# Tail of a delta rule spread over GpSimd, a split norm and an early half projection, with four adaLN pairs moved behind it

### What is the reference?

```python
def step(s, xs):                                   # one chunk of the prompt; a sample is one chunk
    u_b, w_c, qk_c, qd_c, kd_c, dec_c = xs
    u = u_b - jnp.einsum('nhck,nhkv->nhcv', w_c, s)
    o = jnp.einsum('nhck,nhkv->nhcv', qd_c, s) + jnp.einsum('nhij,nhjv->nhiv', qk_c, u)
    s = s * dec_c[..., None, None] + jnp.einsum('nhck,nhcv->nhkv', kd_c, u)
    return s, o
...
o = rms_norm(o, o_gain) * jax.nn.silu(z)
out_a = o.reshape(n, length, H_A * DV_A)
...
out_b = b_gate * causal_dwconv(bx_ext, conv_b_w)
y = jnp.concatenate([out_a, out_b], axis=-1) @ w_out
...
x = x + g1 * y
h = rms_norm(x, norm2) * (1 + sc2) + sh2
x = x + g2 * hier_moe(h, ...)
```

### What was edited?

GpSimd multiplies the sample states by their decay and makes the masked updates, in two buffers. The norm of the delta rule's outputs runs in two parts: chunk 0 and the samples, then chunk 1; the product with gain and gate comes before the norm's factor. The last level of the solve leaves out an unused step. The first three chunks of the output projection begin with their convolution half, ahead of the concatenated outputs. Four of the twelve adaLN pairs of this stage run in the second norm and the router, where they stand in for `keep_warm`; their weights are loaded behind the first two twins of expert weights.

```diff
-        ue = arena[0:NS, AT_AT + 2048:AT_AT + 3072].rearrange("p (b v) -> p b v", b=NB)
+        ue = [arena[0:NS, x:x + D].rearrange("p (b v) -> p b v", b=NB) for x in (AT_AT, GAM_AT)]
...
+        NORM_COLS = {"early": [(0, P), (NP_, NS)], "late": [(P, P)]}
+        last_decay = sc8[:, 0, 0:4]
...
+                if s == 64:
+                    fills(M, ("kS", 2), ("dve", ("r", 2)))
+                    makes(M, "dve", ("r", 2))
                 for t in ts:
                     fills(M, ("XPt", s, t), ("dve", ("xt", s, t)))
-                    fills(M, ("XP", s, t), ("dve", ("xi", s, t)))
-                    makes(M, "dve", ("xt", s, t), ("xi", s, t))
+                    makes(M, "dve", ("xt", s, t))
+                    if not last_level(s, t):
+                        fills(M, ("XP", s, t), ("dve", ("xi", s, t)))
+                        makes(M, "dve", ("xi", s, t))
...
             def sample_states(h):
-                makes(M, "dve", ("ue", h))
                 for j in range(2):
                     fills(M, ("ds", h, j), ("dve", ("ds", h, j)))
                     makes(M, "dve", ("ds", h, j))
 
+            def norm_of(part):
+                fills(M, ("nss", part), ("act", ("ns", part)))
+                makes(M, "act", ("ns", part))
+                makes(M, "dve", ("nr", part))
+
+            makes(M, "dve", ("egl",))
             solve(0)
-            from_state(2)
-            fill()
-            outputs(0)
-            prompt_state(0)
             solve(2)
-            fill()
-            from_state(1)
-            outputs(2)
-            fill()
+            fills(M, ("s", 0), ("dve", ("s", 0)))
+            makes(M, "dve", ("s", 0))
+            fills(M, ("o", 0), ("dve", ("ct", 0)))
+            fills(M, ("o", 2), ("dve", ("o", 2)))
+            makes(M, "dve", ("o", 2))
+            makes(M, "act", ("osq", 0), ("osq", 2))
+            fills(M, ("kS", 1), ("dve", ("r", 1)))
+            makes(M, "dve", ("r", 1), ("ct", 0), ("ct", 2))
+            sample_states(0)
             solve(1)
-            sample_states(0)
-            fill()
-            outputs(1)
-            prompt_state(1)
-            makes(M, "act", ("osq",))
+            norm_of("early")
             sample_states(1)
-            fill()
-            fills(M, ("l2ss", 2), ("act", ("l2s", 2)))
-            makes(M, "act", ("l2s", 2))
-            makes(M, "dve", ("l2r", 2))
+            fills(M, ("o", 1), ("dve", ("ct", 1)))
+            makes(M, "act", ("osq", 1))
+            makes(M, "dve", ("ct", 1))
+            for i in range(2):
+                fills(M, ("nb", "early", i), ("dve", ("on", i)))
+                makes(M, "dve", ("on", i))
+            norm_of("late")
             sample_states(2)
-            fill()
-            for h_ in range(H):
-                fills(M, ("l2bc", 8 + h_), ("dve", ("on", h_)))
-                makes(M, "dve", ("on", h_))
             sample_states(3)
-            fill(len(rest_units))
-            makes(M, "dve", ("cat",))
+            while done["unit"] <= len(rest_units):
+                fill()
+            align_out()
+            fills(M, ("oh", 0), ("dve", ("xo0", 0)))
+            fills(M, ("nb", "late"), ("dve", ("cat",)))
+            fills(M, ("s", 1), ("dve", ("s", 1)))
+            makes(M, "dve", ("cat",), ("s", 1))
+            for m in range(1, EARLY_OUT):
+                fills(M, ("oh", m), ("dve", ("xo0", m)))
...
+        MID_PAIRS = ada_pairs(0, 20, 24) + ada_pairs(1, 4, 8)
+        REST_PAIRS = ada_pairs(0, HEAD_UNITS, 20) + ada_pairs(1, 0, 4)
+        EARLY_OUT = 3
...
+                for m in range(EARLY_OUT, C):
+                    tile_of["oh", m] = place()
+                tiles(("row", *MID_PAIRS[0]), 1)
+                tiles("norm02", 1)
+                tiles(("turn", *MID_PAIRS[0]), 1)
+                tiles("nbc02", 1)
+                tiles(("row", *MID_PAIRS[1]), 1)
+                tiles("lg0", 1)
+                tiles(("turn", *MID_PAIRS[1]), 1)
+                tiles("rt0", 1)
+                tiles("ht0", 6)
+                tiles(("row", *MID_PAIRS[2]), 1)
+                tiles("rk0", 1)
+                tiles(("turn", *MID_PAIRS[2]), 1)
+                tiles(("row", *MID_PAIRS[3]), 1)
+                tiles(("turn", *MID_PAIRS[3]), 1)
...
-                    after(sp, "dve", ("cat",))
+                    after(sp, "dve", ("s", 1))
...
+                    for m, a in REST_PAIRS:
+                        for u in (a, a + 1):
+                            load(ada_unit(m, u), wide(I["w_ada"][m], 256 * u))
                     for u in range(4):
                         load(unit_of["out0"] + u, wide(I["w_out_even"][0], 256 * u))
+                    load_experts(0, 0, 2)
+                    for m, a in MID_PAIRS:
+                        for u in (a, a + 1):
+                            load(ada_unit(m, u), wide(I["w_ada"][m], 256 * u))
...
-                load_experts(l)
+                load_experts(l, 0 if l else 2, 3 * PAIRS)
+                load_more(l)
...
+            after(pool, "act", ("eG", 2))
+            full(pool, tile_of["kq",])
+            for h in range(H):
+                last_rows = eG[:, h, NP_ + LS - 1:T:LS]
+                result("pool", ("dec", h), pool.tensor_tensor(
+                    states[:, :, h, :], states[:, :, h, :], last_rows.unsqueeze(2).to_broadcast([P, NB, P]), ALU.mult))
+            after(pool, "act", ("u", 2))
+            for h in range(H):
+                if h >= 2:
+                    full(pool, tile_of["ds", h - 2, 1])
+                result("pool", ("ue", h), pool.tensor_tensor(
+                    ue[h % 2], uu[0:NS, 2, h, :].unsqueeze(1).to_broadcast([NS, NB, P]),
+                    K("batch_rows", NS).unsqueeze(2).to_broadcast([NS, NB, P]), ALU.mult))
...
-                    project_chunk(f"out{l}", m, tile_of[f"out{l}"] + m, rhs)
+                    if l == 0 and m < EARLY_OUT:
+                        out_half(m, 0, rhs)
+                    else:
+                        project_chunk(f"out{l}", m, out_tile(l, m), rhs)
                 k = tile_of[f"norm{l}2"]
-                claim(pe, tile_of[f"ht{l}"])
-                keep_warm(tile_of[f"ht{l}"], 3)
+                if l == 0:
+                    ada_step("row", *MID_PAIRS[0])
+                else:
+                    claim(pe, tile_of[f"ht{l}"])
+                    keep_warm(tile_of[f"ht{l}"], 3)
                 claim(pe, k)
                 after(pe, "dve", ("acc", f"{l}2", C - 1))
                 filled(token_squares(B(k), C - 1, True, True), k)
-                keep_warm(tile_of[f"ht{l}"], 1)
+                if l == 0:
+                    ada_step("turn", *MID_PAIRS[0])
+                else:
+                    keep_warm(tile_of[f"ht{l}"], 1)
+
+            def out_half(m, half, rhs):
+
+                k = out_tile(0, m)
+                u = unit_of["out0"] + m // 2
+                if half:
+                    need_unit(pe, u)
+                    claim(pe, k)
+                for c in range(4 * half, 4 * half + 4):
+                    ins = pe.matmul(B(k)[:, 0:T], slot(u)[:, c, P * (m % 2):P * (m % 2) + P], rhs(c),
+                                    start=(half == 1 and c == 4), stop=(half == 0 and c == 3))
+                if not half:
+                    filled(ins, k)
...
-                after(pe, "dve", f"rt{l}")
-                keep_warm(tile_of[f"rt{l}"], 2)
+                if l == 0:
+                    ada_step("row", *MID_PAIRS[2])
+                else:
+                    after(pe, "dve", f"rt{l}")
+                    keep_warm(tile_of[f"rt{l}"], 2)
...
-                keep_warm(tile_of[f"rt{l}"], 3)
+                if l == 0:
+                    ada_step("turn", *MID_PAIRS[2])
+                    ada_step("row", *MID_PAIRS[3])
+                    ada_step("turn", *MID_PAIRS[3])
+                else:
+                    keep_warm(tile_of[f"rt{l}"], 3)
...
+                    elif what == "nss":
+                        after(pe, "act", ("osq", 1 if i[0] == "late" else 2))
+                        claim(pe, k)
+                        for h in range(H):
+                            for a, n in NORM_COLS[i[0]]:
+                                ins = pe.matmul(B(k)[CG * h:CG * h + CG, a:a + n], K("one").to_broadcast([P, CG]),
+                                                squares(2, h)[:, a:a + n], start=True, stop=True, skip_group_check=True)
+                        filled(ins, k)
+                    elif what == "nb":
+                        after(pe, "dve", ("nr", i[0]))
+                        claim(pe, k)
+                        n0 = 0
+                        for h in range(H) if i[0] == "late" else range(2 * i[1], 2 * i[1] + 2):
+                            for a, n in NORM_COLS[i[0]]:
+                                ins = pe.matmul(B(k)[:, n0:n0 + n], K("ident")[:, CG * h:CG * h + 1].to_broadcast([P, P]),
```

(137 more changed lines are left out.)

92 lines of the change are left out of this document (57 added, 35 removed).

### What does the profiler show before the change?

One profiled execution on the slowest core, in us unless ns is written; L12 is line 12 of the kernel. 1 busy time (PEld: TensorE's weight loads), 2 busy tenths in 40 slices (PEclk: granted clock), 3 DMA queues, 4 the chain that ended last, 5 costly groups with the idle time before them and its releaser, 6 DMA issues. The chain is left out here.

```text
span 1192.1 us, 16916 instructions
## 1 busy us (share of the span) xinstructions
PE 1061.6 (89%) x7014; PEld 689.7 (58%) x7014; DVE 410.4 (34%) x955; ACT 295.2 (25%) x580; POOL 97.4 (8%) x142
## 2 busy tenths in 40 slices
PE   2799999898799999999976999888899999999975
PEld 1599777775466444444425999555476444444424
DVE  0667443444426112111125432544426211111115
ACT  0564310121014111111112543544314111111104
POOL 0302000100101000000022000200001000000020
PEclk9689999998799999999996999999999999999997
DMA  9966321599463899999995444798781799999972
GB/s 279 351 235 181 102 72 49 172 293 325 158 261 137 333 420 421 420 420 421 421 382 175 139 163 142 255 324 305 236 346 37 307 420 420 422 421 419 420 282 62
DMA packets 129696, 332.22 MB, mean 279 GB/s; under 512 B 12270, under 2 KB 96270, under 8 KB 102982
## 3 DMA queue, kind: packets, MB, share of 16 engines
q1 hardware_dynamic: 115652, 304.87, 67.7%
q0 software_dynamic: 9152, 22.93, 5.7%
q10 hardware_dynamic: 4802, 3.18, 1.1%
HBM read 319.86 MB, written 26.42 MB: 290 GB/s over the span
## 5 line engine op out<-in xcount | busy, mean ns | idle before, releaser
L1648 PE MATMUL bank<-arena 128*64 128x512 f32 x768 | 232.2, 603 | 12.9 <-DMA ring<-in_w_exp_up_dram 9.5
L1648 PEld LDWEIGHTS bank<-arena 128*64 128x64 f32 x768 | 73.8, 139 | 122.5 <-issue 122.5
L1648 PE MATMUL bank<-ring,arena 128*64 128x512 f32 x256 | 119.4, 622 | 8.7 <-DMA arena<-in_w_exp_up_dram 8.7
L1944 ACT ACTIVATE arena<-bank 128x512 f32<-128x512 f32 (+7 forms) x159 | 78.6, 525 | 193.2 <-PE bank L1194 48.8
L1670 PE MATMUL bank<-ring,scratch 128*64 128x512 f32 x512 | 120.6, 614 | 1.3 <-issue 1.3
L1192 PE MATMUL bank<-hTh,wh 128*128 128x320 f32 x304 | 97.5, 321 | 10.3 <-DVE hTl L2366 9.5
L2315 DVE SCALAR_TENSOR_TENSOR scratch<-scratch,gslot,bank 128x256 f32<-128x256 f32 x32 | 21.7, 678 | 237.9 <-ACT scratch L2181 237.9
L1228 PE MATMUL bank<-hT,ring 128*128 128x320 f32 x352 | 98.0, 435 | 0.6 <-issue 0.6
L1193 PE MATMUL bank<-hTl,wh 128*128 128x320 f32 x304 | 96.4, 317 | 0.0
L1194 PE MATMUL bank<-hTh,wl 128*128 128x320 f32 x304 | 96.3, 317 | 0.0
L1228 PEld LDWEIGHTS bank<-hT,ring 128*128 128x128 f32 x352 | 65.9, 190 | 27.5 <-issue 1.3
(11 more groups left out here) (338 smaller groups left out, 1469.2 us busy)
## 6 DMA issues: line engine op xcount, KB each, us to landing
ring<-in_w_exp_down_dram SPq DMA_DIRECT2D x64, 1024.0 KB, 18.6
arena<-in_w_exp_gate_dram SPq DMA_DIRECT2D x48, 1024.0 KB, 15.9
arena<-in_w_exp_up_dram SPq DMA_DIRECT2D x48, 1024.0 KB, 18.0
ring<-in_w_ada_dram SPq DMA_DIRECT2D x44, 1024.0 KB, 9.1
ring<-in_w_exp_gate_dram SPq DMA_DIRECT2D x16, 1024.0 KB, 16.4
ring<-in_w_exp_up_dram SPq DMA_DIRECT2D x16, 1024.0 KB, 18.2
ring<-in_w_in_even_dram SPq DMA_DIRECT2D x14, 1024.0 KB, 9.7
ring<-in_w_qkv_odd_dram SPq DMA_DIRECT2D x8, 1024.0 KB, 13.3
```

Source lines behind the costliest of these rows:

```text
L1648: ins = pe.matmul(bank[GU_BANKS[h]][SLOTS * w:SLOTS * w + SLOTS, :].rearrange("p (w f) -> p w f", w=2), hg[:, q % 2, c, s0:s0 + SLOTS], we ...
L1944: return act.activation(dst, src, ACT.Copy)
```

### How fast was the old version?

| | |
|---|---|
| time, median of 3 runs | 1195.19 us (1193.98 to 1197.56) |
| profiled execution | 1194.3 us, span 1192.1 us |
| busy: TensorE, its weight loads | 1061.6 us (89%), 689.7 us (58%) |
| busy: VectorE, ScalarE, GpSimd | 410.4 us (34%), 295.2 us (25%), 97.4 us (8%) |
| GB/s in the slices 10 to 14 of 40 (268 to 417 us) | 325, 158, 261, 137, 333 |
| GB/s in the slices 15 to 20 (417 to 596 us, experts of layer 0) | 420, 421, 420, 420, 421, 421 |
| mean granted TensorE clock | 0.949 |

### What was predicted before the run?

The prediction took turn-taking between VectorE and TensorE at the delta rule's end as the bound. Concatenation 27 us earlier, 5 credited for half chunks and 4 charged for pairs put the experts 28 us sooner: 1167 us, range 1155 to 1184.

### What happened to the run time?

The edit saved 1.1% of the run time.

The changed kernel takes 1181.25 us (median of 4 runs, 1180.58 to 1183.70) against 1196.38 us for the kernel before, run beside it: a ratio of 0.9885, 95% interval 0.9863 to 0.9906. That is faster by 13.7 us by the ratio and by 15.1 by the medians. The forecast was 1167 us, 28 us faster, so about half of it came. The profiled execution took 1181.86 us with a span of 1180.0 us; source lines of this kernel lie higher than those of the kernel before.

A forecast was written before the change was run, and what follows sets the result against it.

The forecast's parts named there:

- VectorE and TensorE hand one another work in turn: Delta rule's end: mask and decay products on VectorE hold up TensorE; moving them to GpSimd helps bring concatenation 27 us earlier.
- The decay can be done before the solves: Delta rule: GpSimd's decays, an estimated 2.2 us per 1,024 columns, can run early; last solve some 6 us sooner.
- I charge 4 us: Norm and router: four moved adaLN pairs cost about 12 us in gaps dummy products filled; 4 us charged.
- 3/16 of 37.0 us, of which I credit 5: Output projection: three half chunks move ahead of the concatenation, 6.9 us of work, of which 5 us are credited.
- What follows shifts with them: Behind the experts' start, 28 us sooner: everything later shifts equally, if the expert weights are there in time.
- the strongest way to a slower kernel: Expert stage: weights queue behind adaLN weights, four buffers empty, about 20 us, about 1200 us in all; slower given 0.08.

### Why the kernel became faster, and by half of what was forecast

**Main cause.** The change gained 14 to 15 us (1181.25 against 1196.38), and the gain hangs on the four masked updates of the sample states moving to GpSimd. With the decays kept on VectorE ahead of the solves, the kernel took 1172.64 us with the masked updates on GpSimd and 1195.15 us with them on VectorE, the time of the kernel before (1193.72 us beside these two). In VectorE's list they stand between TensorE's products: TensorE waited 11.6 us for four of them, its granted clock was 0.57 from 275 to 300 us, and it needed 56.9 us from the solve of the prompt's chunk 0 to the projection instead of 28.6. Without this part the rest gained nothing that shows: with masks and decays on VectorE, the split norm, the half chunks and the moved pairs, all kept, left the time at a ratio of 1.0015 (0.9990 to 1.0039). What the split norm and the half chunks add beside GpSimd's masks is not shown, as no run with these masks on GpSimd leaves them out; nor is it shown that an earlier place in VectorE's own list would not have done.

**The forecast's sum.** For the first expert product of layer 0 it was 27 us from the earlier concatenation, plus 5 from the half chunks, less 4 for the pairs: 28. The traces show 23.4 + 4.5 - 9.7, which makes 18.2 (18.3 read directly), and of these 12.1 were left at the end. So 3.6 us were missing at the concatenation, 0.5 in the projection, 5.7 in norm and router, and 6.2 behind.

**"VectorE and TensorE hand one another work in turn": right.** That was the reason given for the long tail, and taking the masks out of the turn removed it. The concatenated outputs were ready at 295.6 us; 292 was forecast.

**"The decay can be done before the solves" on GpSimd: the step that failed.** The forecast priced GpSimd's products by their own length (an estimated 2.2 us each, measured 2.04) and, as they stand early, put their cost to the others at nothing. They cost VectorE 5.8 us while they ran (7.93 us for five operations of the convolution that take 2.14 in the kernel before), in front of the solves, and with the half clock behind it the solve of chunk 0 came 7.2 us later than without them: it started 31.4 us after the products of keys and queries with the sample states, and 24.2 us after them both with GpSimd's decays cut from 1,024 columns to one and with full decays on VectorE. The last solve, forecast 6 us sooner, came 3.0 us sooner (274.4 against 277.4). In the total, full decays on VectorE gave 1172.64 us (8.6 us less than the changed kernel by the medians, 5.6 by the ratios to the kernel before; runs from 1165.92 to 1177.49), and the one-column decays, which leave most of the decay out, 1168.35 us (13 us less). The size in the total is known no better than that.

In these two the first expert product came at 356.4 and 357.0 us, 28 us before that of the kernel before. That this is the forecast's number is in part luck: the concatenation came 2 to 3 us earlier than forecast (289.4 and 290.1 us), norm and router took 34.5 us instead of the forecast's 32.8, and 4.0 us of the gain are a spell of half clock in the router that did not come there, for a reason that no run shows.

The Trainium skill, page "SBUF — State Buffer", section "Who interferes with whom", says that VectorE and GpSimd share a pair of SBUF ports as an exclusive lock, and that a VectorE instruction with two SBUF inputs contends with a GpSimd instruction that reads SBUF, while one with at most one SBUF input outside the two-port modes does not. This trace agrees: four VectorE operations with two SBUF inputs took 4.25 and 2.16 us for the two pairs, about one for each of GpSimd's products of 2.04 us, instead of 1.19 and 0.56, and later reciprocals of one SBUF input took 1.35 us for two beside GpSimd and 1.36 without. The first operation held up (1.52 us instead of 0.39) multiplies a single SBUF tensor by factors, one per partition; in which mode it ran is not shown.

**"I charge 4 us" for the pairs in norm and router: right at full clock, and the clock was not full.** Norm and router took 38.5 us instead of 28.8. With the moved pairs and a granted clock of 1.00 throughout, in the two runs with the masks on VectorE, they took 32.8 us, 4.0 more than without pairs: the charge. The other 5.7 us are the two spells of half clock, at 0.53 from 332.7 to 336.2 us and at 0.52 from 353 to 363 us: with the first alone it was 34.5 us, so the second cost 4.0. The forecast reckoned with weight passes of 1.93 us at full clock; here they took 3.52 and 2.96. Why the clock fell is open, as the same pairs ran at full clock elsewhere. The order costs 1.8 us: with the step that frees the third pair's bank moved ahead of the router's maxima, norm and router took 32.7 us instead of 34.5, each with the first spell alone, and the kernel 1176.07 us. The pairs' move as a whole gained nothing: with the pairs back in the tail, norm and router took 28.8 us again, the tail 10.4 us more, and the kernel 1180.34 us, the changed kernel's time.

**"3/16 of 37.0 us, of which I credit 5" for the half chunks: right in the number, by luck.** The projection's main run took 32.5 us instead of 37.0. About 2.2 us of that (an estimate, 8 of 128 products) are the first half chunk, which ran ahead of it at 291.57 us in 2.40 us of TensorE's own time and filled no wait. The other two half chunks open the main run, which began at 295.60 us, just when the concatenated outputs were ready (295.59 us), so they covered no wait either. The rest, a little over 2 us, is the clock: in the kernel before the run began at 0.50 of full speed (319 to 322 us), in the changed kernel at 1.00.

**"What follows shifts with them": right for the experts, not quite for layer 1.** The expert stage took 238.6 us against 238.0, so the late weights that the forecast feared as the strongest way to a slower kernel did not matter: their last transfers were issued at 355.7 us, ahead of the first buffer's release at 373.7. From 18.3 us at the first expert product, 12.1 were left at the end of the profiled executions. Layer 1 from its first projection to the output projection took 210.2 us, 203.3 before, and 203.7 to 207.7 in the six experiments, whose layer 1 is the same; where the clock was at half, one of its eight rounds took about 14.8 us instead of 13.3, once in the kernel before and three times in the changed one. Why it was so often at half there is open.

### What carries over to other kernels?

An operation is priced by whom it makes wait: four products of 1.2 us between two engines' steps cost over 20 us, and the same products on an engine that took 1.9 us for each kept TensorE waiting for none of them. Before work goes to GpSimd, look at what VectorE does in that stretch: products there of SBUF inputs were held up one by one, so place GpSimd's beside operations on PSUM, or put the work into VectorE's own waits. Moving fillers out of a tail pays only where they cost less than there: here four pairs took 10 us out of the tail and made norm and router 9.7 us longer, 4.0 at full clock and 5.7 by half clock.

### What did the runs show of the hardware that was not expected?

A second collision of the changed kernel, in its timeline:

```profile
274.27 0.74 DVE L2473 SCALAR_TENSOR_TENSOR arena<-bank,colsO,arena 128x512 f32<-128x512 f32 x1
274.36 1.89 POOL L1203 TENSOR_TENSOR arena<-arena,const 64x1024 f32<-64x1024 f32 x1 [0.83 <-PE bank L1580]
...
274.93 1.61 DVE L2473 SCALAR_TENSOR_TENSOR arena<-arena,colsO 128x256 f32<-128x256 f32 x1
...
277.23 1.89 POOL L1203 TENSOR_TENSOR arena<-arena,const 64x1024 f32<-64x1024 f32 x1 [0.98 <-PE bank L1580]
...
277.65 1.35 DVE L2753 RECIPROCAL arena<-arena 128x128 f32<-128x128 f32 x2
```

Beside GpSimd's masked updates one VectorE product of SBUF inputs took 1.61 us (0.48 us in the runs with the masks on VectorE); a product that reads a PSUM bank (0.74 us, and 0.74 with the masks on VectorE) and the reciprocals of one SBUF input (1.35 us for two, 1.36 without GpSimd beside them) were not held up. GpSimd itself was hardly slower for it: 1.89 us, against 1.87 where VectorE read PSUM banks beside it.

GpSimd took 2.04 us for a product of 1,024 columns by 128 rows where VectorE took 1.17 to 1.21, and 1.87 to 1.89 for one of 64 rows where VectorE took 1.15 to 1.21. The Trainium skill, page "GPSIMD Engine Reference", section "4.1 Engine selection", sends element-wise work to VectorE, as about two times slower on GpSimd for two inputs. The ratio here is 1.6 to 1.7. On the place this case's measurement decides otherwise: with the masked updates on the slower engine the kernel was 22 us faster (1172.64 against 1195.15 us), as TensorE no longer waited for VectorE's steps.
